# A two-layer pooling and retention decoder on eight cores: first loads reordered and row vectors loaded to all partitions, drains of the down projection spread over steps, the output stored in three parts

### What does this kernel compute?

```python
def rms_norm(x, gain):
    xf = x.astype(jnp.float32)
    var = jnp.mean(xf * xf, axis=-1, keepdims=True)
    return (xf * lax.rsqrt(var + EPS) * gain.astype(jnp.float32)).astype(x.dtype)

def pool_mixer(h, w_groups, scale):     # per group g: trailing mean over 2/4/8/16 tokens, minus the token
    ...
    y = jnp.einsum('bsgc,gcd->bsgd', diff, w_groups.astype(jnp.float32)).reshape(b, s, d)
    return (y * scale.astype(jnp.float32)).astype(h.dtype)

def conv_glu(h, w_up, conv_w, conv_b, w_down):
    u = h @ w_up
    up = jnp.pad(u, ((0, 0), (CONV_WIDTH - 1, 0), (0, 0)))
    c = conv_b
    for tap in range(CONV_WIDTH):
        c = c + up[:, tap:tap + s] * conv_w[tap]
    gate, val = jnp.split(c, 2, axis=-1)
    return (jax.nn.silu(gate) * val) @ w_down

def reference(x, positions, norm_gain, pool_w, pool_scale, ret_w_in, ret_gn_gain,
              ret_w_out, mlp_w_up, mlp_conv_w, mlp_conv_b, mlp_w_down):
    for layer in range(DEPTH):          # DEPTH = 2
        gains = norm_gain[layer]
        h = rms_norm(x, gains[0])
        j = layer // N_MIXERS
        if layer % N_MIXERS == 0:
            m = pool_mixer(h, pool_w[j], pool_scale[j])
        else:
            m = retention(h, positions, ret_w_in[j], ret_gn_gain[j], ret_w_out[j])
        x = x + rms_norm(m, gains[1])
        h = rms_norm(x, gains[2])
        f = conv_glu(h, mlp_w_up[layer], mlp_conv_w[layer], mlp_conv_b[layer], mlp_w_down[layer])
        x = x + rms_norm(f, gains[3])
    return x
```

### What does the change do?

Start: tiles 0 and 1 of x with their tables are loaded first, then the row `pool_scale` to all 128 partitions (512 KB instead of 4 KB), the small tables, the four parts of the map, tile 2, and the row `gain_post` to all partitions (again 512 KB instead of 4 KB). The two products that spread the rows, the copy of `gain_post` out of PSUM and the clearing of both row tiles are gone; TensorE opens with 16 idle products, not 13, 4 and 3 at three places. TensorE mixes tiles 0 and 1 and then projects both in halves of the groups; tile 0 is now split in halves too. Up projection: for slice pair 3 the kept base and the second quad come ahead of the taps. Down projection: one drain operation a step instead of all after the product, and the loads of x for tiles 5 to 7 wait for later steps. End: the output is stored in parts of 512, 256 and 256 columns, the second from ScalarE's queue.

```diff
+LAST_PARTS = ((0, 4), (4, 6), (6, 8))
...
-        SPLIT_IN_HALVES = 1
+        HALVED_TILES = 2
 
         def split_parts(t):
 
-            return t + 1 + (t >= SPLIT_IN_HALVES)
+            return t + 1 + min(t + 1, HALVED_TILES)
...
             load_tile(0)
             sp.dma_start(mix_m[:, 0:G * P], pool_tables[:, 0:G * P]).then_inc(table_in[0], 16)
-            sp.dma_start(small[:, :], small_tables).then_inc(small_in, 16)
-            sp.wait_ge(rows_cleared, 2)
-            sp.dma_start(pool_scale_b[0:1, :], first_row(pool_scale)).then_inc(rows_in[0], 16)
-            load_map(0)
-            load_map(1)
-            sp.dma_start(gain_post[0:1, :], first_row(norm_gain[0, 1])).then_inc(rows_in[1], 16)
             load_tile(1)
             sp.dma_start(mix_m[:, G * P:], pool_tables[:, G * P:]).then_inc(table_in[1], 16)
-            load_map(2)
-            load_map(3)
+            sp.dma_start(pool_scale_b[:, :], first_row(pool_scale).broadcast_to([P, d])).then_inc(rows_in[0], 16)
+            sp.dma_start(small[:, :], small_tables).then_inc(small_in, 16)
+            for g in range(G):
+                load_map(g)
             load_tile(2)
+            sp.dma_start(gain_post[:, :], first_row(norm_gain[0, 1]).broadcast_to([P, d])).then_inc(rows_in[1], 16)
             edge_rows = x.rearrange("(t s) c -> s t c", s=P)[P - WMAX:, EDGE_FIRST - 1:TT - 1, :]
             sp.dma_start(x_edge[0:EDGE_ROWS, :], edge_rows).then_inc(edge_in, 16)
             sp.dma_start(edge_m[0:EDGE_ROWS, :], edge_tables).then_inc(edge_in, 16)
...
-            for n in range(2):
+            for n in (0, 2):
                 sp.wait_ge(out_ready, n + 1)
-                sp.dma_start(out[:, n * HALF:(n + 1) * HALF], y_tok[:, n * HALF:(n + 1) * HALF]).then_inc(out_done, 16)
-            sp.wait_ge(out_done, 32)
+                sp.dma_start(out[:, last_part(n)], y_tok[:, last_part(n)]).then_inc(out_done, 16)
+            sp.wait_ge(out_done, 48)
...
-            pool.memset(gain_post[:, :], 0.0).then_inc(rows_cleared, 1)
...
             for t in range(TH, TT):
-                pool.wait_ge(slice_done, DOWN0 + 3 * KD + 3 * (t - TH + 1))
+                pool.wait_ge(slice_done, DOWN0 + 3 * KD + (3, 18, 24, 30)[t - TH])
...
-            FIRST_IDLE, SECOND_IDLE, THIRD_IDLE, X2_IDLE = 13, 4, 3, 18
+            FIRST_IDLE, X2_IDLE = 16, 18
...
             def pool_project(t, groups=range(G)):
-                if t != SPLIT_IN_HALVES:
+                if t >= HALVED_TILES:
                     pe.wait_ge(d_split, split_parts(t))
                 if t >= 2:
                     pe.wait_ge(yn_done, t - 1)
@@ -1127,7 +1126,7 @@
                 for g in groups:
                     if t == 0:
                         pe.wait_ge(pw_split, g + 1)
-                    if t == SPLIT_IN_HALVES and g % (G // 2) == 0:
+                    if t < HALVED_TILES and g % (G // 2) == 0:
...
-            def spread(row, bank):
-
-                for n in range(2):
-                    last = mm(ps[:, bank + n, :], ones[:, :], row[:, n * HALF:(n + 1) * HALF], start=True, stop=True)
-                last.then_inc(rows_spread, 1)
-
             pe.wait_ge(eps_done, 1)
             keep_busy(FIRST_IDLE, 5)
-            pe.wait_ge(rows_in[0], 16)
-            spread(pool_scale_b, SCALE_BANK)
-            keep_busy(SECOND_IDLE, 5)
             pool_mix(0)
-            pe.wait_ge(rows_in[1], 16)
-            spread(gain_post, 4)
-            keep_busy(THIRD_IDLE, 3)
-            pool_project(0, range(G // 2))
-            pe.wait_ge(gain_kept, 1)
             pool_mix(1)
-            pool_project(0, range(G // 2, G))
-            pool_project(1)
+            for half in range(2):
+                for t in range(HALVED_TILES):
+                    pool_project(t, range(G // 2 * half, G // 2 * (half + 1)))
             pool_mix(2)
             mix_edges()
...
             def pool_high(t):
                 act.wait_ge(pool_done, t + 1)
-                if t == SPLIT_IN_HALVES:
+                if t < HALVED_TILES:
...
             first_root(0)
+            first_root(1)
+            pool_high(0)
             map_high(0)
-            pool_high(0)
             map_high(1)
-            act.wait_ge(rows_spread, 2)
-            run(gain_post[:, :], pair(4), ACT.Copy).then_inc(gain_kept, 1)
-            first_root(1)
+            pool_high(1)
             map_high(2)
             map_high(3)
-            pool_high(1)
             first_root(2)
...
+            def keep_base(i):
+                wait_product(act, i, MADE1)
+                wait_quad(act, i - 2, GOT_12)
+                run(base_t[:, i % 2, :], ps[:, quad_bank(i, 0), :], ACT.Copy).then_inc(base_kept, 1)
+
...
             for i in range(CLASSIC, FT):
                 act.wait_ge(slice_done, 2 * i)
                 act.wait_ge(w_summed, 2 * (i - CLASSIC) + 2)
                 run(sum_hi[:, SUM4, :], sum4_f[:, :], ACT.Copy).then_inc(sub_hi_done, 1)
+                if i == CLASSIC + 1:
+                    keep_base(i)
...
-                wait_product(act, i, MADE1)
-                wait_quad(act, i - 2, GOT_12)
-                run(base_t[:, i % 2, :], ps[:, quad_bank(i, 0), :], ACT.Copy).then_inc(base_kept, 1)
+                if i != CLASSIC + 1:
+                    keep_base(i)
...
+            act.wait_ge(out_ready, 2)
+            act.dma_start(out[:, last_part(1)], y_tok[:, last_part(1)]).then_inc(out_done, 16)
...
-            dve.memset(pool_scale_b[:, :], 0.0).then_inc(rows_cleared, 1)
...
                     ins = stt(out=pw_raw[:, k, :], in0=pw_raw[:, k, :], scalar=gain_first[:, k:k + 1],
-                              in1=pair(SCALE_BANK)[:, g * GW:(g + 1) * GW], op0=ALU.mult, op1=ALU.mult)
+                              in1=pool_scale_b[:, g * GW:(g + 1) * GW], op0=ALU.mult, op1=ALU.mult)
                 ins.then_inc(pw_scaled, 1)
 
             scale_table(0)
+            scale_table(1)
             dve.wait_ge(small_in, 16)
-            dve.wait_ge(rows_spread, 1)
+            dve.wait_ge(rows_in[0], 16)
             scale_map(0)
             scale_map(1)
             pool_low(0)
-            scale_table(1)
             scale_map(2)
             scale_map(3)
             pool_low(1)
...
                 if u == 0:
-                    dve.wait_ge(gain_kept, 1)
+                    dve.wait_ge(rows_in[1], 16)
...
+            def second_quad(i):
+                base = base_t[:, i % 2, :]
+                wait_product(dve, i, MADE6)
+                wait_kept(dve, i, 1)
+                tt(base, ps[:, quad_bank(i, 1), :], base, ALU.add).then_inc(quad_done, 1)
...
+                base = base_t[:, i % 2, :]
+                if i == CLASSIC + 1:
+                    second_quad(i)
                 if i > CLASSIC:
                     older_taps(i - 1, 0, u_t[:, 0, :], 2 * i)
                 if CLASSIC + 1 < i < FT - 1:
                     split_w(2 * i + 2)
 
-                base = base_t[:, i % 2, :]
-                wait_product(dve, i, MADE6)
-                wait_kept(dve, i, 1)
-                tt(base, ps[:, quad_bank(i, 1), :], base, ALU.add).then_inc(quad_done, 1)
+                if i != CLASSIC + 1:
+                    second_quad(i)
                 wait_sub_hi(dve, i, SUB22)
                 tt(w22_lo[:, :], raw_of(2 * i + 1)[:, HALF:d], f32(w22_hi[:, :]), ALU.subtract).then_inc(sub_split, 1)
-                if i > CLASSIC + 1:
+                if i > CLASSIC + 2:
                     make_gated(i - 1)
...
                 if i == CLASSIC + 1:
                     split_w(2 * i + 2)
+                if CLASSIC < i <= CLASSIC + 2:
                     make_gated(i - 1)
...
+            def drain_steps(product):
+                return 2 * TH if product == 5 else TH
+
+            def drain(product, late):
+                t = late // 2 if product == 5 else late
+                bank = ps[:, bank_of(product, t), :]
+                if product == 6:
+                    dve.wait_ge(drained_a, t + 1)
+                    tt(base_y[:, t, :], bank, y_st1[:, t, left], ALU.add).then_inc(drained_v, 1)
+                elif product == 7:
+                    dve.wait_ge(drained_v, t + 1)
+                    tt(y_st0[:, t, left], bank, base_y[:, t, :], ALU.add).then_inc(drained_v, 1)
+                elif product == 5 and late % 2 == 0:
+                    dve.wait_ge(drained_v, TH + t + 1)
+                    tt(y_st1[:, t, right], bank, base_y[:, t, :], ALU.add)
+                elif product == 5:
+                    tt(y_st0[:, t, right], bank, y_st0[:, t, left], ALU.add).then_inc(drained_v, 1)
+                elif product == 4:
+                    dve.wait_ge(drained_v, 2 * TH + t + 1)
+                    tt(y_st0[:, t, left], bank, y_st0[:, t, left], ALU.add).then_inc(drained_v, 1)
+                else:
+                    tt(y_st1[:, t, left], y_st1[:, t, left], bank, ALU.subtract).then_inc(drained_v, 1)
+
             for n in range(4, STEPS_DOWN):
                 low_step(n)
```

(42 more changed lines are left out.)

### What does the profiler show before the change?

One profiled execution on the slowest core, in us unless ns is written; L12 is line 12 of the kernel. 1 busy time (PEld: TensorE's weight loads), 2 busy tenths in 40 slices (PEclk: granted clock), 3 DMA queues, 4 the chain that ended last, 5 costly groups with the idle time before them and its releaser, 6 DMA issues.

```text
span 1095.0 us, 15796 instructions; the slowest of 8 cores (1087.3 to 1095.0 us)
## 1 busy us (share of the span) xinstructions
PE 1078.7 (99%) x6260; PEld 947.5 (87%) x6260; DVE 768.4 (70%) x985; ACT 476.1 (43%) x720; POOL 310.9 (28%) x331
## 2 busy tenths in 40 slices
PE   8999999999999999999999999999999999999997
PEld 7998888888888888888788778899889999999996
DVE  3899999988988889877966668983454402434466
ACT  5864444434344444434543347661216212124365
POOL 2569326645366346110010003110004100301220
PEclk9999999999999999999999999999999999999999
DMA  8531466465655646448858866853338526998992
GB/s 231 180 116 39 110 140 141 135 136 148 140 144 126 150 119 164 111 108 234 224 190 244 248 197 187 252 210 103 99 108 289 193 77 195 337 326 281 293 292 85
DMA packets 68878, 194.46 MB, mean 178 GB/s; under 512 B 8098, under 2 KB 9458, under 8 KB 68804
## 3 DMA queue, kind: packets, MB, share of 16 engines
q1 hardware_dynamic: 50244, 138.35, 41.3%
q0 software_dynamic: 18560, 55.09, 19.7%
HBM read 157.76 MB, written 40.89 MB: 181 GB/s over the span
## 4 chain that ended last, share of the span: by engine, by line
PE 81%; DVE 11%; DMA 4%; ACT 2%; issue 1%; SPq 0%; DVEq 0%; ACTq 0%
PE ps L1040 20%; PE ps L1042 20%; PE ps L1041 20%; PE ps L1338 16%; DMA w_raw<-in_weights 2%; DVE ring_lo L1956 2%; DMA w_corner<-in_weights 2%; DVE conv L2085 1%; PE ps L1380 1%; PE ps L1103 1%; PE ps L1078 1%; DVE w_lo L1906 1%; DVE t_lo L2106 1%; DVE y_stp L1972 1%; DMA pool_scale_b<-in_pool_scale 0%
## 5 line engine op out<-in xcount | busy, mean ns | idle before, releaser
L1040 PE MATMUL ps<-a_hi,w_hi 128*128 128x512 f32 (+1 forms) x416 | 149.6, 360 | 0.1
L1042 PE MATMUL ps<-a_hi,w_lo 128*128 128x512 f32 (+1 forms) x416 | 148.4, 357 | 0.0
L1041 PE MATMUL ps<-a_lo,w_hi 128*128 128x512 f32 (+1 forms) x416 | 148.4, 357 | 0.0
L1040 PE MATMUL ps<-ring_hi 128*128 128x512 f32 x308 | 121.6, 395 | 3.6 <-DVE ring_lo L1956 2.7
L1041 PE MATMUL ps<-ring_lo,ring_hi 128*128 128x512 f32 x308 | 120.6, 392 | 0.0
L1042 PE MATMUL ps<-ring_hi,ring_lo 128*128 128x512 f32 x308 | 120.6, 392 | 0.0
L2085 DVE SCALAR_TENSOR_TENSOR conv<-u_t,cols,conv 128x1023 f32<-128x1023 f32 x80 | 104.6, 1308 | 19.1 <-ACT conv L1640 17.5
L1041 PE MATMUL ps<-t_lo,sum_hi 128*128 128x512 f32 x240 | 93.4, 389 | 0.0
L1040 PE MATMUL ps<-t_hi,sum_hi 128*128 128x512 f32 x240 | 93.4, 389 | 0.0
L1042 PE MATMUL ps<-t_hi,sum_lo 128*128 128x512 f32 x240 | 93.4, 389 | 0.0
L1040 PEld LDWEIGHTS ps<-a_hi,w_hi 128*128 128x128 f32 x416 | 78.6, 189 | 11.6 <-issue 0.3
(11 more groups left out here) (330 smaller groups left out, 2558.7 us busy)
## 6 DMA issues: line engine op xcount, KB each, us to landing
w_raw<-in_weights SPq DMA_DIRECT2D x94, 512.0 KB, 5.0
raw_more<-in_weights SPq DMA_DIRECT2D x48, 512.0 KB, 8.4
w_own<-in_weights SPq DMA_DIRECT2D x32, 512.0 KB, 5.6
sum_scratch<-conv POOLq DMA_DIRECT2D x62, 256.0 KB, 4.0
w_raw<-in_weights SPq DMA_DIRECT2D x44, 256.0 KB, 4.9
w_raw<-sum_scratch SPq DMA_DIRECT2D x42, 256.0 KB, 4.0
w_raw<-g_scratch SPq DMA_DIRECT2D x32, 256.0 KB, 4.0
g_scratch<-conv POOLq DMA_DIRECT2D x11, 512.0 KB, 5.2
```

The source lines that it names most:

```text
L1040: mm(dst, lhs[0], rhs[0], start=start, stop=False, skip_group_check=more)
L1041: mm(dst, lhs[0], rhs[1], start=False, stop=False, skip_group_check=more)
L1042: return mm(dst, lhs[1], rhs[0], start=False, stop=stop, skip_group_check=more)
```

### How long did it take before?

| | |
|---|---|
| time, median of 3 runs | 1095.86 us (1095.25 to 1096.11) |
| profiled execution | 1096.82 us; span of its slowest core 1095.0 us |
| spans of the 8 cores | 1087.3 to 1095.0 us |
| granted TensorE clock, mean of a core | 0.994 to 1.000 |
| TensorE busy | 1078.7 us (99% of the span) |
| VectorE, ScalarE, GpSimd busy | 768.4, 476.1, 310.9 us |
| moved by DMA | 194.46 MB, mean 178 GB/s |

### Faster or slower?

The edit cost 1.0% of the run time.

The change made the kernel slower: 1106.07 us (median of 4 runs, 1103.41 to 1112.53) against 1095.55 us (median of 4, 1094.96 to 1096.11), a ratio of 1.0105 with a 95% interval of 1.0067 to 1.0142. The profiled execution took 1105.51 us; all eight cores are longer, 1097.0 to 1103.7 us against 1087.3 to 1095.0. The slowest core of the profiled executions thus lost 8.7 us of the 10.5.

A forecast was written before the change was run, and what follows sets the result against it. TensorE, busy 99% of the span, was taken as the bound, so only its idle stretches and removed work pay; 2 (start) + 2.5 (drains) + 0.3 (quad) + 0.2 (end) = 5 us gave 1090.9 us, range 1087.5 to 1094.5.

The forecast's parts named there:

- The drains, one a step: Down projection near 633 us: one addition a step instead of product 5's eight in one go removes TensorE's 2.5 us wait.
- The start: First 30 us: mix of tile 2 could start some 6 us earlier; counted as 2 us after later loads and roots.
- the two rows of 512 KB: Start loads: at 240 GB/s about 2 us more ahead of tile 2 and 4 us ahead of tile 3.
- a slower outcome: Start: broadcast loads well below 240 GB/s delay map and tile 3, tile 3's mix 5 us later; about 1098 us; slower 0.04.
- the low part of that tile comes behind ScalarE's roots: Start: ScalarE takes tile 3's root before tile 2's high part, putting that part at about 28 us or somewhat before.
- The reordered quad: Kept base and second quad ahead of the taps for slice pair 3: removes 0.3 us.
- The output in three parts: End of kernel: last addition of 0.75 us is cut in two, so the last store starts at most 0.2 us earlier.

### Why was the prediction wrong?

The forecast was 1090.9 us, 5 us faster, and the kernel became 10.5 us slower: 1106.07 us against 1095.55.

**The step that failed: the late loads of x were left out of the sum.** The main cause of the measured outcome is one line. The change makes GpSimd's loads of x for tiles 5 to 7 in the down projection wait for steps 18, 24 and 30 of the last four products instead of 6, 9 and 12. These loads aren't needed early, but they stand in GpSimd's stream ahead of its additions of x and y for tiles 0 to 3. On the slowest core the last load went out at 674.59 us instead of 621.29, the first addition started at 675.14 us instead of 663.04, ScalarE stood for 9.0 us in front of the root that needs it, the high half of the next weights stood behind that root, VectorE's low half behind the high half, and TensorE stood for 4.3 us and then ran partly at the lower clock. The down projection took 221.7 to 221.8 us on every core, where seven of the eight had taken 212.9 to 215.1. The forecast gave this part of the change no term at all. That line alone, put into the kernel before, made it 5.9 us slower (1155.94 against 1150.0 us, on a chip with a lower clock) and brought the same chain of waits. With that line alone taken back from the change, no wait of TensorE for a low half was left on any core, and the time on that chip was 1151.88 us against 1150.0, a ratio of 1.0013 (0.999 to 1.0036). The whole change was not timed on that chip: 5.9 and 1.9 us add up to 7.8 there, and for the 10.5 us only the stages tell, where the down projection makes 6.7 to 8.9 us on seven cores.

**The drains, one a step, were priced at a gain of 2.5 us.** The wait was real, but it belonged to core 5 of one execution. Its timeline before the change shows VectorE waiting 3.75 us for a load of weights at 621.76 us, 3.5 us before the eight additions begin, and then TensorE's wait:

```profile
621.76 0.69 DVE L1933 TENSOR_TENSOR w_raw<-w_raw,w_column 128x512 f32<-128x512 f32 x1 [3.75 <-DMA w_raw<-in_weights]
...
631.90 0.50 PE L1040 MATMUL ps<-ring_hi 128*128 128x512 f32 x1 [2.50 <-DVE ring_lo L1956]
```

All eight cores make these eight additions in one go, but on the other seven all waits for low halves of the stage came to 0.2 to 1.4 us. Core 1 was only 0.4 us shorter in span than core 5 with 0.7 us of such waits, because its up projection began at 70.0 us, so removing the wait alone could move the time of that execution by no more than about those 0.4 us. One execution of the slowest core showed an accident of that core, and the forecast read it as the kernel's. The drains one a step do no harm that the traces show: with them and the loads of x early TensorE was busy from 665 to 700 us (core 4), the stretch in which it waited with the loads late.

**The start was priced at a gain of 2 us and cost 2.3.** The term had the wrong sign. The change loads tiles 0 and 1 first and loads two row vectors to all partitions, 512 KB each instead of 4 KB. That the two rows of 512 KB would delay what stands behind them was in the forecast, with x for tiles 2 and 3 as the victims. The map was hit first: it stands behind the scale row, and it is scaled from 13.3 us instead of 9.6 (means over the cores), and the mix of tile 2 begins at 25.9 us instead of 25.2, not 2 us earlier. The first product of the up projection began at 67.92 us instead of 65.66. With the loads of x early and the scale row alone loaded as 4 KB again and spread by a product, the mix of tile 2 began at 22.1 us and the up projection at 65.5, and the time on another chip fell by 2.0 us (1149.85 against 1151.88 us). With the whole start of before it fell by 3.2 us, to 1148.73 us. The forecast named a slower outcome too: about 1098 us if the two loads ran well below 240 GB/s, so that the map and tile 3 come late. Its condition was not met (225 GB/s in 0 to 35 us on core 5). The map was late all the same, by 3.7 us; with the small row it was scaled from 12.0 us, so the row's size makes a little over 1 us of that and the new order the rest. The start accounts for 2 to 3 us, not for the 10.5.

**The clock was left out of the start.** Before, TensorE was granted a mean of 0.94 in 10 to 40 us, after 0.78. Idle products at two of the places where it stood (with the loads of x early) raised that from 0.81 to 0.87 and moved the up projection by 0.35 us only, so those two waits are not what costs. Another wait stands after the mix of tile 2: the low part of that tile comes behind ScalarE's roots, as the forecast said, and one of them in turn behind the edge table, which the forecast didn't look at. With the scale row as 4 KB, ScalarE stood 2.6 to 4.1 us for that table, TensorE stood for 1.8 to 3.5 us by core, where it had stood for at most 0.6 us in the kernel before, and the mix of tile 3 took 3.75 us. That the mix of tile 2 at 22.1 us brought next to nothing at the up projection fits this wait. In the changed kernel itself only cores 3 and 4, whose mix of tile 2 came earliest, had it (2.3 to 2.4 us).

What takes the clock down at the mix of tile 3 is open. That mix took 3.75 to 3.76 us on all eight cores after the change, but 3.55 to 3.75 us on four of the eight before it as well, behind waits of at most 0.6 us; the other four took 2.0 us behind waits of 0.6 us, and their up projection began at 63.2 to 65.0 us instead of 65.6 to 70.0. How much of the loss is wait and how much clock was not separated. A product that keeps TensorE busy in this wait, an earlier load of the edge table, and the row `gain_post` as 4 KB, which is issued directly ahead of the edge rows and their table, were not tried. The Trainium skill, page "TensorE: Matmul & The Clock Gate", Part 1, says that "the default state is throttled, and activity releases the throttle"; by that rule a wait is paid twice. The traces agree in the down projection, where the seven products after the wait of 4.3 us took 0.49 to 0.80 us instead of 0.39; at the mix of tile 3 they don't tell, since it took 3.75 us behind a wait of 2.4 us and behind one of 0.6 us alike.

**The quads and the end.** The reordered quad was priced at 0.3 us; the up projection became 1.4 to 1.8 us shorter on seven cores (430.6 to 430.8 us instead of 432.0 to 432.5). The 0.3 us were again read on the slowest core: on the other seven TensorE's waits for `u_t` in this stage came to 0.9 to 1.2 us before and are gone after. On core 5 it became 2.0 us longer, with waits for `u_t` of 2.3 us of which one took 2.0, and why that one came is open. The output in three parts was priced at 0.2 us and gave nothing that shows: the part behind the down projection lasted 379.0 to 379.2 us against 378.9 to 379.1.

### What carries over to other kernels?

A wait for a transfer's buffer in an engine's stream holds back everything behind it on that engine, however early the operands of the rest are there; when a wait is moved to a later step, look up what stands next in that stream and when it is due, and follow the chain from there to the busiest engine. Read a wait that a forecast wants to remove on all cores, not on the slowest one alone. A row that is loaded to all partitions moves 512 KB instead of 4 in front of what stands behind it, which cost about 2 us here; the products that spread the small row took 1.9 us on TensorE, in a stretch in which it would have waited.

### What did the runs show of the hardware?

- A stop of TensorE in a stream that is otherwise dense costs more than its length. After the change core 0 spent 8.7 us more in the down projection with 4.6 us of waits in it; the granted clock of 680 to 700 us on core 5 was 0.91, and the first products after the stop took 0.80 and 0.63 us instead of 0.39. Core 5 of the kernel before is a second case: 3.5 us of waits, the longest 2.5, in a stage of 219.4 us, where the other seven cores took 212.9 to 215.1.
- The granted clock in dense products is not the same in every session and on every core. In the profiles of the two kernels all eight cores were granted a mean of 0.99 to 1.00 over the whole program. On the two chips of the experiments most cores were granted 0.99 to 1.00 in the up projection and, behind it, down to 0.81 for long stretches: with the loads of x early on the second chip, core 0 did 97 products at 0.81 in 640 to 665 us and core 4 did 103 at 0.89. The kernel before took 1181.4 and 1150.0 us there instead of 1095.6. The Trainium skill, page "TensorE: Matmul & The Clock Gate", Part 1, tells of a limit to 13/16 of the clock once three cores of a die run dense products; 0.81 agrees with it on those two chips behind the up projection. The 0.99 to 1.00 of the up projection there and of the whole first profiles, with all eight cores in dense products, don't, so the measurement decides for each chip and stage. On the first of the two chips no difference between the kernels was left in the times, while waits and their chains could still be read.
- GpSimd holds its additions behind a load that waits in its stream (675.14 us, right after 674.59). The Trainium skill, page "TensorE: Matmul & The Clock Gate", section "Architectural detail: the array is 16× 32×32, not 1× 128×128", calls the queues of ScalarE and VectorE strict FIFO and GpSimd's too, for each of its cores; this trace agrees.
